# First feed-forward of a two-block transformer kernel: two groups of seven products per column block, seeded PSUM banks, seven raw weight slots

## The chip, the cores and the metric

The kernel runs on 1 core of a Trainium2 chip. The metric is the device time of one execution in microseconds (us): 2477.52 us before the change, the median of 3 runs (2476.24 to 2479.26).

The engines are called PE (TensorE, matrix products), PEld (its weight loads), DVE (VectorE), ACT (ScalarE), POOL (GpSimd, which here only issues DMAs) and SP (SyncE, which here issues the weight loads). They run independently and wait for each other through semaphores.

## The reference, cut to what matters

Two transformer blocks run one after the other on 256 tokens of width 2048. The change touches the feed-forward of the first block:

```
h = rmsnorm(x, norm_ffn)
x = x + (silu(h @ w_gate) * (h @ w_up)) @ w_down      # 2048 -> 5632 -> 2048
```

All is float32. Attention, retention, the merge and the second feed-forward (`w_ffn_up_2`, a causal convolution, `w_ffn_down_2`) are computed by the same kernel and are not changed.

## The kernel before, in words

Work goes in steps. A step is one weight tile of 512 rows by 512 columns (1 MB, held as 128 partitions x 4 x 512), and `STEP` numbers all steps of the program. Each float32 tile is split into two float32r halves, and so is the activation; a product is then three matmuls (hi x hi, hi x lo, lo x hi) for each 128 rows. A step therefore passes through four engines in turn:

- SP loads the tile into a raw slot (line 791). It first waits until the step that used the slot last has been split (`lo_ready`). There are four ring slots and, in the feed-forwards, two more (`raw_more`, line 524).
- ACT copies it to `w_hi` (line 1384). The copy of step t waits until PE has finished step t - 4, because `w_hi` and `w_lo` are rings of four.
- DVE subtracts and writes `w_lo` (line 1917). Both engines call `split(t + LEAD)` with LEAD = 3 in the code of step t.
- PE does the products: 12 matmuls of 512 columns for a product on 128 tokens, 24 for both halves of the tokens (`both`).

The 5632 columns are taken as 11 blocks of 512. Block 0 is done directly. For blocks 1 to 10 the pair of `w_gate` and `w_up` tiles is treated as a 2 x 2 block matrix times the two token halves, and a Winograd form computes it with seven products in place of eight. Row blocks 0 and 1 of the weights go this way (P1 to P7); row blocks 2 and 3 go partly through half-size products (E1, E5, E46, E73) and partly directly (G3, U3). The products that need sums of weight tiles (P5, P6, P7, P4 and the E forms) have their sums made by DVE in the raw slot (`weight_sum`, lines 1874 to 1891), one or two steps ahead.

`ORDER_WIDE` (line 47) is the order of the 17 steps of a block, ORDER_WIDE_LAST that of the last one. D0 to D3 in it are the four column quarters of `w_down` for the block before: its hidden result is turned (transposed) by PE after steps 0 and 1 of the block (TURNS, `hid_turn_half`, line 1209), split again into hi and lo, and multiplied. `hid_turn_half` waits for `hid_ready`, which `gated_sums` (line 2334) gives after multiplying silu(gate) by up on DVE. Before the change, DVE calls it as its first act in step 0 of the next block.

The four quarters of the down product are copied by ACT to `staged` (`stage_quarter`, line 1648) and added to `x` by DMAs that POOL issues with `accum_op=ADD` (line 822). The parts of a block's seven products are combined outside PSUM: ACT copies some banks (`pair_read_by_act`), DVE adds the others (`pair_read_by_dve`).

PSUM has two pairs of banks `acc` and four banks `misc`; `plan_pairs` and `plan_misc_banks` assign them, `plan_weights` assigns the raw slots: each load takes the slot that is released first.

Of the kernel before, what the change touches and what calls it, by code (L numbers as in the profile page):

```python
# [20 lines left out]
C = 4  # L21
# [46 lines left out]
RAW_SLOTS = 6  # L68
# [9 lines left out]
def order_of(ffn, i):  # L78
    if ffn == 1:
        return ORDER_WIDE if i < NF - 1 else ORDER_WIDE_LAST  # L80
    return ORDER_WIDE2_FIRST if i == 1 else ORDER_WIDE2 if i < NF - 1 else ORDER_LAST2

def two_ahead(order):
# [3 lines left out]
    if order is ORDER_WIDE:  # L87
        return "E73", "P7"
# [4 lines left out]
    return ("P7",) if order is ORDER_WIDE_LAST else ()  # L93
# [65 lines left out]
SUM_STAGES = [stage_ for stage_, names_ in PROGRAM if "P1" in names_]  # L159
# [4 lines left out]
S_PHASES = (["rounds1"] if ROUNDS_1 else []) + ["ffn1", "rounds2", "ffn2"]  # L164
# [62 lines left out]
Sum = namedtuple("Sum", "count slot other other_count made name after")  # L227

def plan_weights():


    loads, steps, sums, more_free = [], [], {}, {}
# [56 lines left out]

    def ffn(which, down_weight, a_weight, a_col, b_weight, b_col):  # L290
# [3 lines left out]
        for i in range(1, NF):  # L294
            with_products(order_of(which, i), a_weight, a_col + i * N, b_weight, b_col + i * N, down_weight,
                          (i - 1) * N, RAW_SLOTS)
# [41 lines left out]
    return loads, steps, sums, more_free  # L338

def plan_pairs():  # L340
# [12 lines left out]
    def ffn(which, first):  # L353
        alternate([(f"ffn{which}", 0, "a"), (f"ffn{which}", 0, "b")], first)
        for i in range(1, NF):
            group((f"ffn{which}", i, "sums"), first)
            if "E1" in order_of(which, i):
                for n in range(Q):
                    spare = order_of(which, i) is ORDER_WIDE_LAST and n == 2
# [118 lines left out]
def build(nc, ins, out):  # L478
# [45 lines left out]
    raw_more = place("w_raw_more", [P, RAW_SLOTS - RING, C, N], F32, ph + 40 * KB)  # L524
# [173 lines left out]
    silu_gate_done = sem("silu_gate_done")  # L698
# [9 lines left out]
    loads, steps, sums, more_free = plan_weights()  # L708
    pairs = plan_pairs()

    def raw_tile(slot):
        return raw[:, slot] if slot < RING else raw_more[:, slot - RING]
# [89 lines left out]
    def _(pool):  # L802
# [1063 lines left out]
    def _(dve):  # L1866
# [485 lines left out]
        for k in range(8):  # L2352
# [9 lines left out]
            if k == 3:  # L2362
                wide_sums(1)
# [269 lines left out]
```

## Time and profile before

| | |
|---|---|
| median of 3 runs | 2477.52 us |
| profiled execution, span from first to last instruction | 2474.5 us |
| PE busy | 2463.8 us (100%), 11266 matmuls |
| DVE busy | 2105.3 us (85%) |
| ACT busy | 1519.2 us (61%) |
| POOL busy | 102.3 us (4%) |
| granted TensorE clock, mean | 0.999 |
| first feed-forward, blocks 1 to 10 | about 446 us to 1064 us of the span |

The profiled execution has no time of its own beside its span; the runs' median lies 3.0 us above the span. Matmuls overlap in the pipeline, so the time of one in a row (389 ns) is not its pitch: the pitch is the distance from one start to the next. The same holds for DVE and ACT, by about 0.1 us.

### The profile page before, as it was taken

The numbers are of one execution on the slowest core, as the hardware profiler recorded it, in microseconds if no ns is written. First come the engines' busy times: TensorE is split into PE (matmuls) and PEld (weight loads), VectorE is DVE, ScalarE is ACT, GpSimd is POOL, SyncE is SP. The second block draws the span as 40 slices with busy tenths as digits, with TensorE's granted clock in tenths as the row PEclk, the third lists the DMA queues.
The fourth block names the chain that finished last, engine by engine and source line by source line (L and its number), as shares of the span: only waits on it lengthen the run. The fifth ranks groups of instructions, "written<-read, shape, count | busy, mean of one in ns | idle before, by whom it ended". The sixth has DMA issues, their size and how long they took to land.

```text
span 2474.5 us, 28461 instructions
## 1 busy us (share of the span) xinstructions
PE 2463.8 (100%) x11266; PEld 2040.7 (82%) x11266; DVE 2105.3 (85%) x1724; ACT 1519.2 (61%) x1448; POOL 102.3 (4%) x96
## 2 busy tenths in 40 slices
PE   9999999999999999999999999999999999999998
PEld 7888888888888888888888888888888888888887
DVE  6977667988888888978788777777799999999997
ACT  7655556566666666665565565444566667766666
POOL 0000000000000000000000000000000000000000
PEclk9999999999999999999999999999999999999999
DMA  9536446677777777775455556557557777777775
GB/s 324 186 136 235 139 153 207 216 237 235 236 236 237 235 238 238 213 251 192 151 187 172 185 204 221 176 168 247 173 194 230 232 233 232 230 230 231 229 247 161
DMA packets 262756, 524.57 MB, mean 212 GB/s; under 512 B 9248, under 2 KB 9248, under 8 KB 262368
## 3 DMA queue, kind: packets, MB, share of 16 engines
q1 hardware_dynamic: 238976, 474.56, 55.8%
q0 software_dynamic: 22784, 46.62, 10.3%
q8 instruction: 90, 1.47, 0.2%
q10 hardware_dynamic: 864, 1.57, 0.2%
q14 instruction: 42, 0.34, 0.0%
HBM read 478.67 MB, written 2.10 MB: 194 GB/s over the span
## 4 chain that ended last, share of the span: by engine, by line
PE 99%; DVE 1%; DMA 0%; ACT 0%; issue 0%; SPq 0%; ACTq 0%; DVEq 0%
PE acc L862 23%; PE acc L866 23%; PE acc L864 23%; PE misc L862 6%; PE misc L866 6%; PE misc L864 6%; PE acc L879 1%; PE acc L875 1%; PE acc L877 1%; PE misc L907 1%; PE misc L915 1%; PE misc L875 1%; PE misc L879 1%; PE misc L877 1%; PE misc L998 0%; PE misc L978 0%
## 5 line engine op out<-in xcount | busy, mean ns | idle before, releaser
L1917 DVE TENSOR_TENSOR w_lo<-w_raw,w_hi 128x2048 fp32r<-128x2048 f32 (+1 forms) x473 | 1059.9, 2251 | 152.4 <-ACT w_hi L1384 151.0
L1384 ACT ACTIVATE w_hi<-w_raw 128x2048 fp32r<-128x2048 f32 (+1 forms) x473 | 892.0, 1890 | 345.5 <-PE acc L866 227.6
L862 PE MATMUL acc<-w_hi,xt_hi 128*128 128x512 f32 x1132 | 447.1, 395 | 0.2
L866 PE MATMUL acc<-w_hi,xt_lo 128*128 128x512 f32 x1132 | 441.3, 390 | 0.0
L864 PE MATMUL acc<-w_lo,xt_hi 128*128 128x512 f32 x1132 | 440.6, 389 | 0.0
L862 PEld LDWEIGHTS acc<-w_hi,xt_hi 128*128 128x128 f32 x1132 | 212.6, 188 | 44.7 <-issue 1.8
L866 PEld LDWEIGHTS acc<-w_hi,xt_lo 128*128 128x128 f32 x1132 | 212.4, 188 | 44.8
L864 PEld LDWEIGHTS acc<-w_lo,xt_hi 128*128 128x128 f32 x1132 | 212.7, 188 | 42.9
L1917 DVE TENSOR_TENSOR w_lo<-w_raw_more,w_hi 128x2048 fp32r<-128x2048 f32 (+1 forms) x99 | 221.8, 2240 | 30.1 <-ACT w_hi L1384 30.1
L1384 ACT ACTIVATE w_hi<-w_raw_more 128x2048 fp32r<-128x2048 f32 (+1 forms) x99 | 186.3, 1884 | 57.5 <-DVE w_raw_more L1887 15.8
L1891 DVE TENSOR_TENSOR w_raw<-w_raw 128x2048 f32<-128x2048 f32 x80 | 182.7, 2283 | 0.0
L862 PE MATMUL misc<-w_hi,xt_hi 128*128 128x512 f32 x452 | 178.8, 396 | 0.0
L866 PE MATMUL misc<-w_hi,xt_lo 128*128 128x512 f32 x452 | 176.3, 390 | 0.0
L864 PE MATMUL misc<-w_lo,xt_hi 128*128 128x512 f32 x452 | 176.0, 389 | 0.0
L1387 ACT ACTIVATE staged<-acc 128x1024 f32<-128x1024 f32 x80 | 82.4, 1030 | 118.0 <-PE acc L866 118.0
L862 PE MATMUL acc<-w_hi,h_hi 128*128 128x512 f32 x320 | 126.0, 394 | 0.0
L866 PE MATMUL acc<-w_hi,h_lo 128*128 128x512 f32 x320 | 124.8, 390 | 0.0
L864 PE MATMUL acc<-w_lo,h_hi 128*128 128x512 f32 x320 | 124.6, 389 | 0.0
L862 PE MATMUL acc<-w_hi,ht_hi 128*128 128x512 f32 x320 | 124.6, 389 | 0.0
L866 PE MATMUL acc<-w_hi,ht_lo 128*128 128x512 f32 x320 | 124.5, 389 | 0.0
L864 PE MATMUL acc<-w_lo,ht_hi 128*128 128x512 f32 x320 | 124.5, 389 | 0.0
L835 POOL DMA_DIRECT2D x<-staged x40 | 47.6, 1191 | 1290.5 <-ACT staged L1387 1276.7
(388 smaller groups left out, 4189.8 us busy)
## 6 DMA issues: line engine op xcount, KB each, us to landing
w_raw<-in_w_in SPq DMA_DIRECT2D x132, 1024.0 KB, 5.1
w_raw<-in_w_ffn_up SPq DMA_DIRECT2D x61, 1024.0 KB, 6.6
w_raw<-in_w_ffn_down SPq DMA_DIRECT2D x42, 1024.0 KB, 5.7
x<-staged POOLq DMA_DIRECT2D x80, 512.0 KB, 6.2
w_raw<-in_w_out SPq DMA_DIRECT2D x32, 1024.0 KB, 5.1
w_raw<-in_w_gate SPq DMA_DIRECT2D x32, 1024.0 KB, 6.2
w_raw<-in_w_down SPq DMA_DIRECT2D x32, 1024.0 KB, 7.3
w_raw<-in_w_up SPq DMA_DIRECT2D x27, 1024.0 KB, 5.2
```

The lines of the kernel that those rows point to most:

```text
L835: pool.dma_start(x[:, :, n * N:(n + 1) * N], staged[k][:], accum_op=ALU.add).then_inc(staged_added[k], 16)
L862: nc.tensor.matmul(bank, hi[:, j, :], w_hi[:, t % RING, j, :], start=first and j == 0, stop=False, skip_group_check=shared)
L864: nc.tensor.matmul(bank, hi[:, j, :], w_lo[:, t % RING, j, :], start=False, stop=False, skip_group_check=shared)
L866: end = nc.tensor.matmul(bank, lo[:, j, :], w_hi[:, t % RING, j, :], start=False, stop=last and j == C - 1, skip_group_check=shared)
L875: nc.tensor.matmul(bank, hi[:, j, :], w_hi[:, t % RING, j0 + j, :], start=new and j == 0, stop=False, skip_group_check=True)
L877: nc.tensor.matmul(bank, hi[:, j, :], w_lo[:, t % RING, j0 + j, :], start=False, stop=False, skip_group_check=True)
L879: end = nc.tensor.matmul(bank, lo[:, j, :], w_hi[:, t % RING, j0 + j, :], start=False, stop=True, skip_group_check=True)
L907: end = nc.tensor.transpose(misc[:, banks[j // 2], (j % 2) * S + tok * P:(j % 2) * S + (tok + 1) * P], src[:, tok, j * P:(j + 1) * P], ide ...
L1384: nc.scalar.activation(w_hi[:, t % RING, rows], raw_tile(steps[t].slot)[:, rows], ACT.Copy).then_inc(hi_ready, 1)
L1387: return nc.scalar.activation(dst, src, func, scale=scale, **kw)
L1891: nc.vector.tensor_tensor(mine, other, mine, ALU.subtract).then_inc(sum_ready, 1)
L1917: nc.vector.tensor_tensor(w_lo[:, t % RING, rows], raw_tile(steps[t].slot)[:, rows], w_hi[:, t % RING, rows].bitcast(F32), ALU.subtract).t ...
```

## The change

Row blocks 2 and 3 of the weights now go through a full second group of seven products, Q1 to Q7, like P1 to P7. A block has 18 steps, all products of 12 matmuls except D0 to D3.

- P and Q products of the same number go into the same PSUM bank. The combination happens in PSUM: ACT copies the bank `alpha` into the banks of other results as a start value ("seed", function `seeds`), and PE adds onto it. `set_bits` issues three matmuls once.
- `x` is handled likewise: `seed_x` copies a quarter of `x` into the bank pair before the down product, `x_back` copies the sum back. The DMAs that added `staged` to `x` are gone from this feed-forward.
- There are seven raw slots (`raw_seventh`).
- The weight sums of P5, P6, P7 and Q5, Q6, Q7 are made by DVE, one step ahead (`two_ahead` is empty for the new orders). Those of P4 and Q4 are made by POOL: a DMA of 1 MB from one raw slot onto another with `accum_op=ADD`. The sum that is built up in the slot (form 5, then 6, then 4) reuses the former one.
- DVE calls `gated_sums` of a block in its step D3, behind `split(t + LEAD)`, and no longer in step 0 of the next.
- The load of `final_row` moves behind the last of these DMAs in POOL's queue.

```diff
-ORDER_WIDE = "P1 G3 P3 E1 D0 P5 E5 D1 E46 P6 U3 P7 P2 E73 D2 P4 D3".split()
-ORDER_WIDE_LAST = "P1 G3 E1 D0 P5 E5 U3 E46 P6 D1 E73 P2 P7 P4 P3 D2 D3".split()
+ORDER_TWO = "P1 Q1 P5 Q5 D0 P6 Q6 D1 P7 P3 Q7 Q3 P2 Q2 D2 P4 Q4 D3".split()
+ORDER_TWO_LAST = "P1 Q1 P5 Q5 D0 P6 Q6 D1 P7 Q7 P3 Q3 P2 Q2 P4 Q4 D2 D3".split()
-RAW_SLOTS = 6
+RAW_SLOTS = 7
+FFN_SLOTS = {1: 7, 2: 6}
...
+            release.update({g + "11": at[g + "4"], g + "12": at[g + "7"],
+                            g + "22": max(at[g + "3"], at[g + "6"] - 1, at[g + "7"] - 1),
+                            g + "21": max(at[g + "2"], at[g + "4"])})
+            forms.update({g + "5": (g + "11", g + "12"), g + "6": (g + "11", g + "22"),
+                          g + "7": (g + "12", g + "22"), g + "4": (g + "11", g + "21")})
...
# POOL
-        pool.wait_ge(tile_used, FFN1_T + 1)
+        for i in range(1, NF):
+            for name in ("P4", "Q4"):
+                form = added[STEP[("ffn1", i), name]]
+                pool.wait_ge(lo_ready, form.after + 1)
+                pool.wait_ge(raw_ready[form.other], form.other_count)
+                pool.dma_start(raw_tile(form.slot), raw_tile(form.other), accum_op=ALU.add).then_inc(
+                    t4_added[form.group], 16)
+        pool.wait_ge(lo_ready, more_free[1] + 1)
         load(final_row[:], ins["norm_final"].partition_broadcast(P), row_loaded)
-        for i in range(1, NF):
-            for n in range(Q):
-                group_read(pool, ("ffn1_down", i - 1, n))
-                k = n % 2
-                pool.dma_start(x[:, :, n * N:(n + 1) * N], staged[k][:], accum_op=ALU.add).then_inc(staged_added[k], 16)
-        pool.wait_ge(lo_ready, more_free[1] + 1)
...
# PE
+        def set_bits():
+            for b in range(3):
+                bank_free(b, before["sums1", 1][b])
+                nc.tensor.matmul(misc[:, b, :], xt_hi[:, 0, 0:P], xt_hi[:, 0:2, :], start=True, stop=True)
...
# ACT
+        def seed_x(m):
+            i, n = m // Q + 1, m % Q
+            if i == NF:
+                return
+            pair, count = pairs["ffn1_down", i - 1, n]
+            act.wait_ge(pair_read[pair], count)
+            group_read(act, ("ffn1_down", i - 2, n) if i > 1 else ("down", 3, n))
+            copy(acc[:, pair], x[:, :, n * N:(n + 1) * N]).then_inc(x_seeded, 1)
+
+        def x_back(i, t, n):
+            pair = pair_of(("ffn1_down", i - 1, n))
+            act.wait_ge(tile_used, t + 1)
+            copy(x[:, :, n * N:(n + 1) * N], acc[:, pair]).then_inc(pair_read[pair], 1)
+            if i < NF - 1 or n == 0:
+                seed_x(Q * (i - 1) + n + 1)
+
+        def seeds(i, t, name):
...
+            if name == last_of(order, "P7", "Q7"):
+                act.wait_ge(drained[1], used[1])
+                act.wait_ge(tile_used, t + 1)
+                copy(misc[:, 1, :], alpha).then_inc(gamma_seeded, 1)
+                copy(hid[:, 1, :], alpha, scale[:, 1:2]).then_inc(alpha_copied, 1)
+            for tok, last in enumerate((last_of(order, "P2", "Q2"), last_of(order, "P4", "Q4"))):
+                if name == last:
+                    act.wait_ge(hid_ready, i)
+                    act.wait_ge(tile_used, t + 1)
+                    copy(gate[:, tok, :], misc[:, tok, :], scale[:, tok:tok + 1], ACT.Silu).then_inc(drained[tok], 1)
...
                 split(t + LEAD)
-                products_read(1, i, t, name, gate, hid)
+                seeds(i, t, name)
                 if k in TURNS:
                     hid_hi_half(i - 1, TURNS.index(k))
...
                 if name[0] == "D":
-                    stage_quarter(1, i, t, int(name[1]))
+                    x_back(i, t, int(name[1]))
...
# DVE
                 t = STEP[("ffn1", i), name]
-                if k == 0 and i > 1:
-                    gated_sums(i - 1)
                 if i == NF - 1 and name == "D2":
                     gated_sums(i)
                 split(t + LEAD)
-                results_read(1, i, t, name, gate, hid)
+                if k > 0 and order[k - 1] == "Q7":
+                    second_up(i)
+                if k > 0 and order[k - 1] == "Q3":
+                    first_up(i, t)
+                if i < NF - 1 and name == "D3":
+                    gated_sums(i)
                 if k in TURNS:
                     hid_lo_half(i - 1, TURNS.index(k))
```

## Rows read from the trace of the kernel before

**Rows 1.** The page's first line and first part.
```profile
span 2474.5 us, 28461 instructions
PE 2463.8 (100%) x11266; PEld 2040.7 (82%) x11266; DVE 2105.3 (85%) x1724; ACT 1519.2 (61%) x1448; POOL 102.3 (4%) x96
```

**Rows 2.** The page's fourth part: chain that ended last, shares by engine.
```profile
PE 99%; DVE 1%; DMA 0%; ACT 0%; issue 0%; SPq 0%; ACTq 0%; DVEq 0%
```

**Rows 3.** Windows, one block each: busy us and instructions by engine, clock, DMA share.
```profile
508.10:570.25 62.15, 62.15 (x280) 51.44 (x279) 55.95 (x35) 39.23 (x28) 4.74 (x4) 1.00 0.78 237
570.25:632.41 62.16, 62.16 (x280) 51.45 (x279) 55.96 (x34) 39.24 (x28) 4.77 (x4) 1.00 0.77 237
```

**Rows 4.** Timeline of PE: step P1, the turn behind it, G3, the second turn.
```profile
569.98 0.39 PE L866 MATMUL acc<-w_hi,ht_lo 128*128 128x512 f32 x1
570.21 0.39 PE L862 MATMUL acc<-w_hi,xt_hi 128*128 128x512 f32 x1
...
572.93 0.60 PE L915 MATMUL misc<-ident,hid 128*128 128x128 f32 x4
573.29 0.48 PE L862 MATMUL misc<-w_hi,xt_hi 128*128 128x512 f32 x1
...
578.87 0.60 PE L915 MATMUL misc<-ident,hid 128*128 128x128 f32 x4
```

**Rows 5.** Timeline of ACT from D2's end on (start, us, idle before it).
```profile
624.41 1.03 ACT L1387 ACTIVATE staged<-acc 128x1024 f32<-128x1024 f32 x1 [2.43 <-PE acc L866]
625.34 1.91 ACT L1384 ACTIVATE w_hi<-w_raw_more 128x2048 fp32r<-128x2048 f32 x1
627.20 1.92 ACT L1384 ACTIVATE w_hi<-w_raw 128x2048 fp32r<-128x2048 f32 x1
```

**Rows 6.** Timeline of DVE over the same stretch.
```profile
627.34 2.29 DVE L1917 TENSOR_TENSOR w_lo<-w_raw_more,w_hi 128x2048 fp32r<-128x2048 f32 x1 [3.12 <-ACT w_hi L1384]
629.55 0.75 DVE L1951 SCALAR_TENSOR_TENSOR gate<-misc,rstd,gate 128x512 f32<-128x512 f32 x1
630.21 2.28 DVE L1917 TENSOR_TENSOR w_lo<-w_raw,w_hi 128x2048 fp32r<-128x2048 f32 x1
632.41 1.22 DVE L2338 TENSOR_TENSOR hid<-hid,gate 128x1024 f32<-128x1024 f32 x1
```

**Rows 7.** Timeline of PE: the turn that follows.
```profile
635.10 0.60 PE L915 MATMUL misc<-ident,hid 128*128 128x128 f32 x4
```

**Rows 8.** Groups of DVE and ACT by line and form, 508 to 1010 us.
```profile
L1891 DVE TENSOR_TENSOR w_raw<-w_raw 128x2048 f32<-128x2048 f32 x20 | 45.7, 2285 | 0.0
L1925 DVE TENSOR_TENSOR ht_lo<-misc,ht_hi 128x512 fp32r<-128x512 f32 x16 | 10.9, 681 | 0.0
L1387 ACT ACTIVATE staged<-acc 128x1024 f32<-128x1024 f32 x33 | 34.0, 1030 | 74.3 <-PE acc L866 74.3
L1387 ACT ACTIVATE hid<-acc,rstd 128x512 f32<-128x512 f32 x8 | 5.3, 665 | 0.0
L1659 ACT ACTIVATE gate<-gate 128x512 f32<-128x512 f32 x16 | 10.0, 623 | 9.8 <-DVE gate L1951 9.8
```

**Rows 9.** DMA issues, 508 to 1010 us, KB each, median us to landing.
```profile
q1 hardware_dynamic: 51036, 101.35, 58.1%
q0 software_dynamic: 8820, 17.02, 19.0%
w_raw<-in_w_down SPq DMA_DIRECT2D x23, 1024.0 KB, 6.7
w_raw_more<-in_w_up SPq DMA_DIRECT2D x14, 1024.0 KB, 5.2
```

**Rows 10.** Instructions on `staged`: the adding DMAs' landing, least, median, most.
```profile
DMA to landing us min/median/max: 5.0/6.2/10.6
```

**Rows 11.** DMA queues, 570 to 582 us: one adding DMA, little beside it.
```profile
q0 software_dynamic: 272, 0.52, 25.5%
```

**Rows 12.** Instructions on `final_row`: its load's landing.
```profile
DMA to landing us min/median/max: 4.6/4.7/4.7
```

More of the change, by code:

```diff
@@ L92, in two_ahead @@
         return "P7", "E5", "E73"
-    return ("P7",) if order is ORDER_WIDE_LAST else ()
+    return ()
 def last_of(order, *names):
@@ L158 @@
 UNIT_STEP = {STEP[stage_, name_]: (stage_, name_) for stage_ in UNITS for name_ in pair_order(stage_)}
-SUM_STAGES = [stage_ for stage_, names_ in PROGRAM if "P1" in names_]
+SUM_STAGES = [stage_ for stage_, names_ in PROGRAM if "P1" in names_ and "Q1" not in names_]
 ROUNDS_1 = [r for r in UNIT_ROUNDS if r < 4]
-S_PHASES = (["rounds1"] if ROUNDS_1 else []) + ["ffn1", "rounds2", "ffn2"]
+S_PHASES = (["rounds1"] if ROUNDS_1 else []) + ["ffn1", "ffn1q", "rounds2", "ffn2"]
 def s_phase(stage):
@@ L227 @@
 Sum = namedtuple("Sum", "count slot other other_count made name after")
+Added = namedtuple("Added", "slot other other_count after group count")
 def plan_weights():
-    loads, steps, sums, more_free = [], [], {}, {}
+    loads, steps, sums, more_free, added = [], [], {}, {}, {}
     free = [-1] * RAW_SLOTS
@@ L337, in plan_weights @@
         sums[t] = sums[t]._replace(count=count)
-    return loads, steps, sums, more_free
+    return loads, steps, sums, more_free, added
 def plan_pairs():
@@ L706, in build @@
     before = plan_misc_banks()
-    loads, steps, sums, more_free = plan_weights()
+    loads, steps, sums, more_free, added = plan_weights()
     pairs = plan_pairs()
     def raw_tile(slot):
-        return raw[:, slot] if slot < RING else raw_more[:, slot - RING]
+        return raw[:, slot] if slot < RING else raw_seventh[:] if slot == 6 else raw_more[:, slot - RING]
     def pair_of(key):
@@ L1143, in ffn_iteration @@
                         ready(i - 1)
-                    products(t, both(pair_banks(pair_of(key)), *((ht_hi, ht_lo) if ffn == 1 else (h2_hi, h2_lo))),
-                             between=within and within.get(name))
+                    products(t, both(pair_banks(pair_of(key)), h2_hi, h2_lo), between=within and within.get(name))
                 else:
@@ L1696, in _ @@
                 split(t + LEAD)
-                products_read(1, i, t, name, gate, hid)
+                seeds(i, t, name)
                 if k in TURNS:
                     hid_hi_half(i - 1, TURNS.index(k))
-                silus = ("D2", "D3") if i < NF - 1 else ("D2", "D2")
-                for tok in range(TOK):
-                    if name == silus[tok]:
-                        silu_gate(i, tok)
+                if i == 1 and k == 1:
+                    seed_x(0)
+                if i == NF - 1 and name == "P2":
+                    seed_x(Q * (i - 1) + 2)
+                    seed_x(Q * (i - 1) + 3)
                 if name[0] == "D":
-                    stage_quarter(1, i, t, int(name[1]))
+                    x_back(i, t, int(name[1]))
                 if i == NF - 1 and name == "D2":
@@ L1901, in split @@
                 return
-            if t not in sums and t >= FIRST:
+            if t not in sums and t not in added and t >= FIRST:
                 dve.wait_ge(raw_ready[steps[t].slot], steps[t].count)
@@ L2336, in gated_sums @@
             group_read(dve, ("ffn1", i, "sums"))
-            dve.wait_ge(silu_gate_done, 2 * i)
+            for tok in range(TOK):
+                bank_read(dve, ("sums1", i), tok)
             nc.vector.tensor_tensor(hid[:], hid[:], gate[:], ALU.mult).then_inc(hid_ready, 1)
```

180 lines of the change are left out of this document (144 added, 36 removed).

## The prediction, made before the changed kernel was run

> **What bounds the kernel now.** I read the page's engine shares first: PE is busy 100% of the span, DVE 85%, ACT 61% [rows 1]. The chain that ended last says the same, 99% PE [rows 2]. A share over the whole span hides stages, so next the windows of single blocks of the first feed-forward: a block takes 62.15 us, PE is busy for all of it and DVE for 55.95 [rows 3]. PE never waits there, so a block costs what PE issues, but DVE has only 6.2 us to spare. The timeline of PE gives the pitch: one start follows another by 0.227 us (569.98 to 570.21), and the 12 matmuls of P1 take 2.72 us (570.21 to 572.93) [rows 4]. A step of 24 is then 5.44 us. A block before has seven products of 12, G3 and U3 of 24, E1, E46 and E73 of 12, E5 of 6 and four D of 24: 270 matmuls, 61.2 us. The rest of 62.15, 0.95 us, is the two turns: 0.36 us to the next matmul (572.93 to 573.29) and a slower restart behind it (24 matmuls in 5.58 us, 573.29 to 578.87) [rows 4].
>
> **Part 1: what PE issues.** A block now has 14 products of 12 and four D of 24, 264 matmuls: 6 x 0.227 = 1.36 us less. Ten blocks give 13.6 us; `set_bits` adds 3 x 0.227 = 0.7 us. If nothing else happens the kernel gains 12.9 us. Adding onto a seeded bank is an ordinary matmul without a start, priced at nothing.
>
> **Part 2: the turn of the hidden result.** This is the step that decides. PE turns block i's result behind the next block's P1, and waits for DVE's `gated_sums`. Take as zero the end of D2 on PE. Behind D2 PE has P4 and Q4 (2.72 each), D3 (5.44) and the next P1 (2.72): it wants the turn at 13.6 us.
>
> What must happen until then stands in the order of the code of ACT and DVE. The copy of the next P1's weights is the fourth step behind D2, so it waits for D2's end (ring of four); in the code it also stands behind D2's `x_back` and the `seed_x` of D3.
>
> - In the trace of before D2 ends at about 624.2: ACT starts its one copy at 624.41, 0.2 later, the weights' copy at 625.34, one copy (0.93) further on, and DVE's split starts at 627.34, idle until then for that copy [rows 5, 6].
> - Now there are two copies of 128x1024: 0.2 to 1.23 and, as the second waits for the first, 1.26 to 2.29. The weights' copy starts at 2.2 and ends at 4.1; its pitch is 1.86 (625.34 to 627.20) [rows 5].
> - DVE then has in order: split of P1, sum for P5, split of Q1, sum for Q5, split of P5, `gated_sums`. A split has a pitch of 2.21 (627.34 to 629.55) [rows 6], a sum the same duration (2285 ns) [rows 8]. The sums stand there because they are made one step ahead and the `gated_sums` call stands behind the split of the step three ahead. From 4.15: 5 x 2.2 = 11.0, so 15.15; `gated_sums` takes 1.22 [rows 6] and ends at 16.4.
>
> PE wanted it at 13.6: it waits 2.8 us. DVE is free at 4.15 to start this, as its previous split (D3's) follows from Q2's end: 0.2, silu 0.6, copy 1.9 and split 2.2 end about half a microsecond before D2 does.
>
> The same walk for before gives 627.34, one split, one bank added, another split, `gated_sums` from 632.41 to 633.63, and PE's turn at 635.10 [rows 6, 7]: 1.5 us in hand. There P5 is in sixth place, so no sum stood between. The change takes away that 1.5 us and 2.8 more.
>
> There are nine such transitions, blocks 1 to 9 (block 0's result is gated in the direct steps as before; block 10's is gated at D2 and turned in the middle of D3, with 8.2 us from Q4's end for silu 0.6 and 1.22). 9 x 2.8 = 25.2 us. Behind the wait DVE is further ahead of PE, so I expect no second one: from P1's split to P7's split DVE has 9 splits, 5 sums, `gated_sums` and two halves of `ht_lo` (0.68 each, 0.6 pitch [rows 8]), 33.2 us in one piece, and each split is ready 1 us or more before its step.
>
> The copy into PSUM (`seed_x`) is not in the trace. Nearest by size and source bank is the `staged` copy, 1.03; a 128x512 copy takes 0.67 [rows 8], a 128x2048 one 1.92 [rows 5]. I take 1.03; the ends move the wait to 2.4 and 3.7 us.
>
> **Part 3: DVE and ACT as a whole.** DVE per block: 18 splits and 6 sums at 2.2 = 52.8, two bank adds 1.3, `gated_sums` 1.2, two halves 1.2: 56.5 us, against 55.95 before [rows 3]. PE needs 60.8. So DVE is at 93% and not the bound by its sum. The seeding copies replace the bank adds on it. ACT had 39.2 [rows 3]; four seeds of x (3.7), about two more 128x512 copies (1.2) and one and a half weight copies (2.7) make 46.9. Neither sets the pace; without the slack of Part 2 an extra microsecond on DVE between D2 and the turn would cost one each block.
>
> **Part 4: the fourth forms by DMA.** Four adding DMAs of 512 KB a block go, two of 1 MB come; the bytes moved are the same. POOL's queue is in order: P4's issue waits for P6's split and the load of P21, and behind it stand Q4's issue and, after block 10, `final_row` (4.7 us to land [rows 12]) and three tables, all needed only after four more steps of 5.44. P21 goes into D1's slot, behind D1's split; Q21 behind P7's split, at 37.3 in the clock of Part 2; a load lands 5.2 to 6.7 us later [rows 9], so Q4's DMA is issued at about 42.6 and P4's 2.3 earlier. ACT's copy of Q4 must start by 59.3 if it is not to push `x_back` (copy 1.9, silu 0.65 and D3's copy 1.9 before D2's next end at 63.6). That leaves 16.7 us; Q2's seed and D3's copy are queued behind it on ACT, and DVE and PE behind those.
>
> An adding DMA of 512 KB lands in 5.0 us undisturbed and 6.2 in the median [rows 10]; undisturbed it keeps the DMA engines busy for 25.5% of 12 us = 3.1 us [rows 11]. 1 MB is then 8.1, and two on one queue 8.1 + 6.1 - 2.3 = 11.9 us from Q21's landing; with the median's factor (6.2/5.0) 14.8. I take that: 1.9 us in hand, no cost. The upper bound has the three loads of that time (D2, D3, the next P11) all served first: a load keeps the engines busy 58.1% of 502 us over 101.35 MB, 3.0 us for its 1.05 MB [rows 9], so 11.9 + 9.0 = 20.9, 4.2 us late at each transition, 38 us in all.
>
> A rule bears on this. The Trainium skill, "DMA: Bandwidth & Descriptors", section "Anatomy of one DMA", fits a DMA issued by GpSimd at 2.0 us plus its bytes over 436 GB/s. It gives 3.2 us for 512 KB, and the trace disagrees: 5.0 at the least for an adding one. By the rule 1 MB would take an estimated 4.4 us and the DMA rival below would fall away; by the row it stands.
>
> **Part 5: the loads.** Seven slots hold P11, Q11, P12, Q12, P22, Q22 and one more. The tight one is D1: it takes D0's slot, issued behind D0's split, and its copy must end before DVE has done half an `ht_lo`, a sum, two splits and a sum (9.4 us), so 7.5 us for landing against 5.2 to 6.7 [rows 9]. Hidden; a landing over 8.5 us would cost PE the excess.
>
> **Sum.** 2474.5 - 13.6 + 0.7 + 25.2 = 2486.8 us of span. The median of before lies 3.0 us over its profiled span, so 2489.8, say 2490 us: 0.5% slower. With the seed's ends it runs from 2486 to 2498.
>
> **Rivals.**
> - The DMA sums come late. For: 1 MB adding DMAs next to loads are new, and the longest landing of 512 KB was 10.6 us [rows 10]. Against: the median. It adds up to 38 us; half of that gives 2509.
> - The turn is not late, and the gain of Part 1 stands: 2477.5 - 12.9 = 2464.6. The mechanism: DVE makes the sums for P5 and Q5 in the idle time that it has before P1's split (from half a microsecond before D2's end to 4.15), so that only three splits stand ahead of `gated_sums`: 4.15 + 6.6 + 1.2 = 12.0, 1.6 before PE wants it. It decides if one and a half of the two sums leave the queue. For: both operands should have landed by then, and PE had 1.5 us in hand before [rows 6, 7]. Against: the calls' order as I read it.
> - The wait is about half of mine, 1.3 us a block, and eats the gain: 2476. It decides from 1.4 us a block on: below it the change gains, above it loses.
> - DVE with its 56.5 us keeps the 6.2 us that its waits for ACT cost before [rows 3]: 62.7 a block, 0.55 more than before: 2477.5 + 5.5 + 0.7 = 2484.
>
> **Chances.** Forecast 0.62, late DMA sums 0.10, DVE bound 0.06, half a wait 0.09, no wait 0.13. What a measurement of this kernel can tell from no change is about 0.2% or 5 us. Slower: 0.62 + 0.10 + 0.06 - a little of the last that falls inside 5 us = 0.76; same 0.09; faster 0.15. The range leaves out the no-wait case and the worst DMA case: 2470 to 2512.
>
> **What would show it.** PE should have 11266 - 60 + 3 = 11209 matmuls. Blocks should be 63.6 us apart, with PE idle about 2.8 us before the first turn of each, released by DVE's `gated_sums`, and nowhere else. On DVE two sums must stand between the three splits ahead of `gated_sums`; on ACT two 128x1024 copies between D2's end and the weights' copy. DMAs from one raw slot to another should land within 15 us, and ACT should not wait for them. The forecast is wrong if PE is still at 100%, if its wait sits at D1 or at Q4's weights, or if `gated_sums` ends before P1 does.

## The result and the profile after

The changed kernel takes 2531.91 us (median of 4 runs, 2529.14 to 2534.47), the kernel before 2477.46 beside it: a ratio of 1.022, 95% interval 1.0205 to 1.0234. The direction was forecast, the size was not: 2490 us, 2470 to 2512. The profiled execution has a span of 2527.3 us, 52.8 more than before.

The head of the page of after, and the first line of its chain of waits (share of the span by engine), which answer to [rows 1, 2]:

```profile
span 2527.3 us, 28377 instructions
PE 2471.5 (98%) x11209; PEld 2041.0 (81%) x11209; DVE 2117.6 (84%) x1684; ACT 1592.7 (63%) x1518; POOL 71.6 (3%) x76
...
PE 78%; DVE 10%; DMA 6%; ACT 4%; issue 2%; DVEq 0%; SPq 0%; ACTq 0%; POOLq 0%
```

PE issues the 11209 matmuls that were forecast, yet is idle for 55.8 us (2527.3 - 2471.5) where it was idle for 10.7, and no longer makes up the chain alone. Its waits in after (what waited <- what ended it: us in all, times, longest):

```profile
PE misc L967 <- DVE hid L2497: 24.9, 9, 2.8
PE acc L914 <- DVE w_lo L2059: 17.4, 8, 4.1
PE acc L901 <- DVE w_lo L2052: 2.4, 1, 2.4
PE misc L967 <- DVEq L2469: 2.1, 1, 2.1
```

The first line is the turn, late by 2.8 us in nine blocks, as worked out. The second is D2 waiting for its weights, which was not forecast. The third is not in the feed-forward. The fourth is the first turn behind block 0.

PE in after, at D2 and at the turn of the same block (start, us, line, operation, idle before); this is the longest of D2's eight waits, which run from 0.8 us to 4.1:

```profile
630.32 0.77 PE L914 MATMUL acc<-w_hi,ht_hi 128*128 128x512 f32 x1 [4.13 <-DVE w_lo L2059]
630.89 0.63 PE L916 MATMUL acc<-w_lo,ht_hi 128*128 128x512 f32 x1
...
633.02 0.62 PE L914 MATMUL acc<-w_hi,ht_hi 128*128 128x512 f32 x1
633.45 0.42 PE L916 MATMUL acc<-w_lo,ht_hi 128*128 128x512 f32 x1
633.71 0.40 PE L918 MATMUL acc<-w_hi,ht_lo 128*128 128x512 f32 x1
...
653.89 1.08 PE L967 MATMUL misc<-ident,hid 128*128 128x128 f32 x4 [2.76 <-DVE hid L2497]
```

DVE's `gated_sums`, which that turn waits for, and the turn of the block before it on PE:

```profile
652.62 1.22 DVE L2497 TENSOR_TENSOR hid<-hid,gate 128x1024 f32<-128x1024 f32 x1
```
```profile
584.20 0.66 PE L967 MATMUL misc<-ident,hid 128*128 128x128 f32 x4 [2.76 <-DVE hid L2497]
```

Windows of after (us, busy time and count of PE, PEld, DVE, ACT, POOL, granted clock, DMA share, GB/s): one block from turn to turn, then four microseconds at the turn that starts it, at D2 and at the turn that ends it.

```profile
584.20:653.89 69.69, 62.80 (x272) 51.27 (x273) 56.85 (x30) 46.55 (x35) 1.68 (x2) 0.98 0.67 211
...
584.00:588.00 4.00, 3.80 (x21) 3.25 (x22) 4.00 (x4) 2.69 (x3) 0.00 (x0) 1.00 0.00 0
...
630.00:634.00 4.00, 3.68 (x10) 2.94 (x11) 4.00 (x5) 3.76 (x3) 0.00 (x0) 0.57 0.68 213
...
654.00:658.00 4.00, 4.00 (x13) 3.33 (x14) 4.00 (x3) 2.40 (x2) 0.00 (x0) 0.58 0.00 0
```

This block takes 69.7 us, the longest of eight; from turn to turn they take 65.8 to 69.7, 67.7 in the mean (62.15 before [rows 3], 63.6 forecast). At 630 and 654 us the granted clock is 0.57 or 0.58: part of the time at the lower level, 1.2 GHz. The seven pitches from 630.32 to 633.45 take 3.13 us; at 0.227 [rows 4] they take 1.59. So where the clock falls, a wait costs its length and about 1.5 us more. It does not fall behind every wait. Over the four microseconds behind the start it is 0.57 to 0.67 at eight of the nine turns and 1.00 at one, 584.20, whose wait is as long; of D2's eight waits only the one of 4.13 us is followed by less than 1.00 (0.60), those of 2.66 and 3.24 are not. The account over the span: 45.1 us more idle time, 12.9 less for 57 matmuls, and PE's busy time higher by 7.7 in spite of these, so 20.6 us of low clock and late starts (what a wait adds to PE's busy time at full clock too: a matmul of 0.39 us has none behind it to overlap with, where the pitch is 0.227): 45.1 + 20.6 - 12.9 = 52.8.

Why D2 is late. POOL's two adding DMAs, SP's load of D2's weights, then ACT and DVE in after:

```profile
608.65 0.85 POOL L872 DMA_DIRECT2D w_raw<-w_raw  x1 [62.12 <-DMA w_raw<-in_w_gate]
611.28 0.83 POOL L872 DMA_DIRECT2D w_raw<-w_raw  x1 [1.79 <-DMA w_raw<-in_w_gate]
```
```profile
609.72 0.37 SPq L842 DMA_DIRECT2D w_raw_more<-in_w_down  x1
```
```profile
625.87 1.91 ACT L1481 ACTIVATE w_hi<-w_raw_more 128x2048 fp32r<-128x2048 f32 x1 [6.56 <-DMA w_raw_more<-in_w_down]
```
```profile
627.88 2.29 DVE L2059 TENSOR_TENSOR w_lo<-w_raw_more,w_hi 128x2048 fp32r<-128x2048 f32 x1 [7.25 <-ACT w_hi L1481]
```

The load is issued at 609.72 and lands 16.1 us later, where a load took 5.2 to 6.7 before [rows 9]. PE waits 4.1 us for it, so a landing of 12 us would have been in time. The queues in after from 612 to 616 us (packets, MB, share of the 16 DMA engines; q0 holds POOL's DMAs, q1 the loads); then, from 510 to 1060, the loads of D2 or D3 into the `raw_more` slots and the adding DMAs onto the ring slots (KB each, median us to landing):

```profile
q0 software_dynamic: 80, 0.66, 103.6%
q1 hardware_dynamic: 32, 0.07, 4.9%
```
```profile
w_raw_more<-in_w_down SPq DMA_DIRECT2D x7, 1024.0 KB, 14.3
...
w_raw<-w_raw POOLq DMA_DIRECT2D x7, 1024.0 KB, 13.5
```

For four microseconds the load moves 0.07 MB. The sums themselves land in 8 to 15 us, as forecast; what they displace is the loads beside and behind them.

### The profile page after: what moved, and what is told of

The parts are those of the page before. It is cut to its first block, busy times and chain, and to the rows that moved or that the text cites. A ratio compares the mean times of both kernels' runs of the same rounds, so it can differ in the third digit from the quotient of the medians.

```text
span 2527.3 us, 28377 instructions
## 1 busy us (share of the span) xinstructions
PE 2471.5 (98%) x11209; PEld 2041.0 (81%) x11209; DVE 2117.6 (84%) x1684; ACT 1592.7 (63%) x1518; POOL 71.6 (3%) x76
## 4 chain that ended last, share of the span: by engine, by line
PE 78%; DVE 10%; DMA 6%; ACT 4%; issue 2%; DVEq 0%; SPq 0%; ACTq 0%; POOLq 0%
PE acc L914 20%; PE acc L918 20%; PE acc L916 20%; DVE w_lo L2059 6%; PE misc L914 4%; PE misc L918 4%; PE misc L916 4%; ACT w_hi L1481 2%; DMA w_raw_more<-in_w_down 2%; DMA w_raw<-in_w_down 2%; PE misc L967 1%; PE misc L959 1%; DVE w_raw L2033 1%; DVE w_raw_more L2033 1%; ACT x L1484 1%
## 5 line engine op out<-in xcount | busy, mean ns | idle before, releaser
L2059 DVE TENSOR_TENSOR w_lo<-w_raw,w_hi 128x2048 fp32r<-128x2048 f32 x457 | 1034.2, 2274 | 169.8 <-ACT w_hi L1481 169.3
L1481 ACT ACTIVATE w_hi<-w_raw 128x2048 fp32r<-128x2048 f32 x457 | 867.9, 1906 | 341.5 <-PE acc L918 184.3
L2059 DVE TENSOR_TENSOR w_lo<-w_raw_more,w_hi 128x2048 fp32r<-128x2048 f32 (+1 forms) x103 | 230.7, 2243 | 41.7 <-ACT w_hi L1481 41.5
L1481 ACT ACTIVATE w_hi<-w_raw_more 128x2048 fp32r<-128x2048 f32 (+1 forms) x103 | 193.3, 1882 | 89.5 <-DVE w_raw_more L2033 22.0
L914 PE MATMUL misc<-w_hi,xt_hi 128*128 128x512 f32 x412 | 162.2, 394 | 0.2 <-DVE w_lo L2059 0.2
L918 PE MATMUL misc<-w_hi,xt_lo 128*128 128x512 f32 x412 | 160.5, 390 | 0.0
L916 PE MATMUL misc<-w_lo,xt_hi 128*128 128x512 f32 x412 | 160.4, 389 | 0.0
L2033 DVE TENSOR_TENSOR w_raw<-w_raw 128x2048 f32<-128x2048 f32 x66 | 150.7, 2284 | 0.1
L914 PE MATMUL acc<-w_hi,ht_hi 128*128 128x512 f32 x320 | 126.2, 394 | 17.7 <-DVE w_lo L2059 17.4
L914 PE MATMUL acc<-w_hi,s_hi 128*128 128x512 f32 x240 | 94.4, 393 | 0.0
L918 PE MATMUL acc<-w_hi,s_lo 128*128 128x512 f32 x240 | 93.5, 390 | 0.0
```

Of the source, the lines that this page charges most:

```text
L914: nc.tensor.matmul(bank, hi[:, j, :], w_hi[:, t % RING, j, :], start=first and j == 0, stop=False, skip_group_check=shared)
L916: nc.tensor.matmul(bank, hi[:, j, :], w_lo[:, t % RING, j, :], start=False, stop=False, skip_group_check=shared)
L918: end = nc.tensor.matmul(bank, lo[:, j, :], w_hi[:, t % RING, j, :], start=False, stop=last and j == C - 1, skip_group_check=shared)
L1481: nc.scalar.activation(w_hi[:, t % RING, rows], raw_tile(steps[t].slot)[:, rows], ACT.Copy).then_inc(hi_ready, 1)
L2033: nc.vector.tensor_tensor(mine, other, mine, ALU.subtract).then_inc(sum_ready, 1)
L2059: nc.vector.tensor_tensor(w_lo[:, t % RING, rows], raw_tile(steps[t].slot)[:, rows], w_hi[:, t % RING, rows].bitcast(F32), ALU.subtract).t ...
```

## The experiments

Times are medians; ratios, with their 95% interval, are to the kernel before.

**e1_gate_first**: the turn is fed one split earlier.

```diff
+                if i < NF - 1 and name == "D3":
+                    gated_sums(i)
                 split(t + LEAD)
-                if i < NF - 1 and name == "D3":
-                    gated_sums(i)
```

> Edit: in step D3, DVE calls gated_sums ahead of split(t + LEAD), so that the sum for Q5 and the split of P5 stand behind it. Chain theory: one loop sets the 69.7 us of a block. It runs from D2's end over x_back, seed_x, the copy and split of P1, DVE's unbroken queue to the split of P3, the load of D2's weights (16 us), its copy and its split, back to D2. The 2.8 us wait at the turn lies inside that loop as slack, so taking it away gives nothing: 2525 to 2535 us, PE no longer waits at the turn, and its wait at D2 grows from 4.1 to about 8 us. Rival, additive: each wait costs its own length, so 9 x (2.8 of wait + 1.6 of slower matmuls behind it) = 39 us go: 2493 us, wait at D2 still about 4 us.

2526.5 us, ratio 1.0199 (1.0184 to 1.0214). PE's waits in e1:

```profile
PE misc L967 <- DVE ht_lo L2067: 22.4, 9, 2.9
PE acc L914 <- DVE w_lo L2059: 22.0, 9, 4.0
```

The first turn is on time, and the second waits in its place: both use one bank, which DVE frees with the first half of `ht_lo`, and that stands behind the same splits and sums. The turn is bound by DVE's queue and not by one call in it. D2's wait grew from 17.4 to 22.0 us in all, though the longest stayed at 4.0, where the expectation had about 8. The time is the chain theory's; that PE would not wait at the turn was wrong.

**e2_no_sums** leaves the adding DMAs out (P4 and Q4 use tiles without their sums), **e3_dve_sums** has DVE make these sums, **e4_small_packets** makes each in four DMAs.

```diff
 # e2, e3: POOL
-                pool.dma_start(raw_tile(form.slot), raw_tile(form.other), accum_op=ALU.add).then_inc(
 # e3: P4 and Q4 planned like the other forms of DVE
-            if name in ("P4", "Q4"):
...
-            elif name in forms:
+            if name in forms:
 # e4: POOL
+                for c in range(C):
+                    pool.dma_start(raw_tile(form.slot)[:, c], raw_tile(form.other)[:, c], accum_op=ALU.add).then_inc(
```

> Edit: the 1 MB adding DMAs of P4 and Q4 are left out (their products are taken with unsummed tiles); everything else stays. Contention theory: D2's weights land late only because the adding DMAs hold the DMA engines; without them the load lands in 5 to 8 us, PE does not wait at D2, and the loop over the turn (63.7 us plus about 1.6 of slower matmuls behind its wait) sets the block: 2477 + 9 x (65.3 - 62.15) - 1 = about 2494 to 2505 us. Rival, slot: D2's load is issued too late because of the slot that it takes; it still lands too late without the adding DMAs, PE waits over 3 us at D2, and the time stays above 2520 us.

> Edit: the sums of P4 and Q4 are made by DVE (two more tensor_tensor of 2.2 us in each block, one step ahead), no adding DMA. Contention theory: as without any sum, D2's load lands in 5 to 8 us; DVE has 60.9 us of work in a block and 4.6 us of waiting for ACT behind D2, 65.5 us a block: 2495 to 2510 us. Rival, the DMAs are worth their price since DVE is the bound: 2525 us or more with DVE over 95% busy in the stage.

> Edit: each 1 MB adding DMA becomes four of 256 KB, one for each 128 rows, so that a partition's run is 2 KB, like that of a weight load, and no longer 8 KB. The same bytes are moved. Packet theory: the load of D2 gets 5 to 11% of the DMA engines beside the adding DMAs because theirs are the larger packets (7.3 KB mean against 2 KB); at equal packets it gets near half, lands in 8 to 10 us, PE waits little at D2, and the time is 2495 to 2508 us. Rival, saturation: the DMA engines have the same work in that stretch, so D2's load lands as late (14 us or more) and the time stays within 1% of 2532.

e2 took 2507.5 us, 1.0121 (1.0106 to 1.0136); e3 2511.11, 1.0139 (1.0124 to 1.0154); e4 2630.4, 1.0621 (1.0603 to 1.0639). The times of e2 and e3 lie 2.5 and 1.1 us above the ranges of the contention theory, e4's far outside both of its own. PE's waits in e2, and then the loads of D2 or D3 into the `raw_more` slots there, from 510 to 1060:

```profile
PE misc L960 <- DVE hid L2490: 24.8, 9, 2.8
PE misc L960 <- DVEq L2462: 2.1, 1, 2.1
```
```profile
w_raw_more<-in_w_down SPq DMA_DIRECT2D x7, 1024.0 KB, 6.0
```

Without the DMAs these loads land in 6.0 us and D2 never waits; the turn's wait is as in after. So the adding DMAs cost 2531.9 - 2507.5 = 24 us, and it is D2's: the span falls by 25.4, of which 17.4 are its waits and 7.0 PE's busy time (2471.5 - 2464.5). e2 is also the forecast's own case, in which the sums cost nothing: its span of 2501.9 stands 15.1 over the forecast's 2486.8. The waits of the turns are the forecast's (24.8 for 25.2); the low clock (0.57 to 0.66 behind seven of the nine, 1.00 behind two) and late starts make 13.6 (PE's busy time 2464.5 less 2463.8 - 12.9), and the first turn 2.1.

e4 bears the contention out for the load: its share beside the adding DMAs is again what it was in before, and it lands in 7.7 us. The queues in before from 605.5 to 608 us, then in e4 from 633 to 640:

```profile
q0 software_dynamic: 148, 0.30, 65.1%
q1 hardware_dynamic: 163, 0.33, 39.7%
```
```profile
q0 software_dynamic: 432, 0.79, 68.3%
q1 hardware_dynamic: 524, 1.04, 40.2%
```

The adding DMAs move more slowly in e4 as well, so the packets' size and this pace are not told apart. The time was missed for another reason. POOL in e4:

```profile
630.73 2.63 POOL L873 DMA_DIRECT2D w_raw<-w_raw  x3 [50.68 <-DMA w_raw<-in_w_gate]
639.54 2.60 POOL L873 DMA_DIRECT2D w_raw<-w_raw  x3 [6.17 <-issue]
647.32 0.87 POOL L873 DMA_DIRECT2D w_raw<-w_raw  x1 [5.19 <-issue]
```

It issues three and then stands for 6.17 us, waiting for nothing that the profile shows. From 510 to 1060 us q0 has 8064 packets for 14.68 MB, where after has 2304 for 16.78; that their number holds POOL back is not shown. The sums came late, and PE waited for their products' weights 98.8 us in all.

**f5_turn_no_sums, f6_d2_first, f7_turn_d2, f8_turn_dve.** In f5, f7 and f8 the turn is fed earlier still: `gated_sums` in Q4's step, the first halves of `ht_hi` and `ht_lo` ahead of P1's split call. f5 has it without the sums, f8 with DVE's sums, f7 with the DMAs. f6 and f7 put D2's load ahead of those of P21 and Q21.

```diff
 # f5, f7, f8: DVE (on ACT hid_hi_half likewise)
+                if i < NF - 1 and name == "Q4":
+                    gated_sums(i)
+                if k == 0:
+                    hid_lo_half(i - 1, 0)
                 split(t + LEAD)
-                if i < NF - 1 and name == "D3":
-                    gated_sums(i)
 # f6, f7: the plan of the loads
+            if name == "P2" and order is ORDER_TWO:
+                need("D2")
```

> Edit: the adding DMAs are left out as before (products of P4 and Q4 with unsummed tiles), and the turn is fed earlier: DVE calls gated_sums at Q4, ahead of that step's split; at P1 ACT copies the first half of the turned result ahead of its weights' copy, and DVE subtracts it ahead of its split. In the run with gated_sums moved alone the wait went to the second turn, because both halves share a bank that DVE frees behind two splits and a sum. Theory: turn and D2 together are all that was lost; with both gone a block costs what PE issues (60.8 us), and the clock does not fall: 2477 - 13 = 2464 us, up to 2470 if the second turn still waits half a microsecond. Rival: DVE with 56.5 us in a block or ACT's longer queue becomes the bound: 2480 us or more.

> Edit: only the order of loads: D2's weights are loaded ahead of P21 and Q21 (blocks 1 to 9), so that this load has landed before the adding DMAs start; these start some 5 us later. The late turn stays. Theory: the load was late because it met the adding DMAs; it now lands in 5 to 7 us, PE no longer waits at D2, and the time is that of the run without sums, 2500 to 2512 us. Rival: the stretch is full whatever the order, so the sums or D3's weights land late in its place and PE waits there: 2520 to 2535 us.

> Both edits, earlier turn and D2's load first, with the sums by DMA: the result is that of the reference. Theory: both waits go: 2464 to 2472 us, 0.2 to 0.5% faster than before the change. Rival: with blocks of 61 us in place of 70 the sums have less time (16.7 us from Q21's landing in a block of 63.6, some 4 us less by the later issue) and ACT waits for Q4's: 2480 to 2510 us.

> Earlier turn, and the sums of P4 and Q4 on DVE, no adding DMA; the result is that of the reference. DVE has 60.9 us of work in a block, PE 60.8. Theory: DVE becomes the bound, with some waiting for ACT behind D2 that it cannot make up: 62 to 65 us a block, 2477 to 2502 us. Rival: DVE runs without gaps and the gain stands, 2466 us.

| | us | ratio (95%) | PE's longest sums of waits |
|---|---|---|---|
| f5 | 2486.47 | 1.0039 (1.0025 to 1.0054) | D0 for `ht_lo` 10.2, second turn 4.0 |
| f6 | 2522.94 | 1.0186 (1.0171 to 1.0201) | first turn 36.0, none at D2 |
| f7 | 2525.34 | 1.0190 (1.0173 to 1.0207) | second turn 17.7, weights of the late sums 14.2 |
| f8 | 2496.72 | 1.0080 (1.0064 to 1.0095) | second turn 12.4, D0 9.1 |

f5 and f6 took the times of their rivals, f8 lies in its theory's range, f7 above both of its own. In f6 the load goes first and is on time, the sums are late in its place, and ACT, which waits for them, hands the lateness on to `x_back` and the turn. ACT's waits in f6:

```profile
ACT w_hi L1483 <- DMA w_raw<-w_raw_more: 27.9, 5, 6.7
...
ACT w_hi L1483 <- DMA w_raw_more<-w_raw_more: 21.5, 4, 6.3
```

Two adding DMAs and the loads of that stretch do not fit between Q21's landing and D2 in either order. f5, with neither named wait, is still 22 us above 2464.6, the time by the count of matmuls: by the spans, 15.6 us more idle time of PE than before (2484.5 - 2458.2 against 10.7) and 7.3 us of late starts (2458.2 less 2450.9), at a clock of 1.00 in these blocks.

**g1 to g4** take two copies (2.06 us) from between D2's end and P1's copy on ACT. g1 is without the sums, g2 has them by DVE, g3 has P4's by one DMA and Q4's by DVE, g4 is g3 with D2's load first.

```diff
 # ACT
                 split(t + LEAD)
+                if i < NF - 1 and order_of(1, i)[k - 1] == "D2":
+                    x_back(i, t - 1, 2)
```

> Leaves out the weight sums of P4 and Q4, has the turn fed earlier as in f5, and places ACT's copies x_back and seed_x of D2 behind the weights' copy of the next P1 instead of ahead of it (two copies, 2.06 us). Theory 'DVE's queue from D2's end to D0': in f5 DVE stood idle 4.27 us behind D2 for P1's copy, and then worked without a break until the second ht_lo half for which D0 waited 1.1 us and the turn 0.5 us. With the copy 2.06 us earlier both waits go (10.2 + 4.0 us of PE's idle time, and about 6 us of low clock and late starts behind them): 2464 to 2473 us, PE waits under 4 us in all, at D0 and the turn none. Rival 'PE's own issue and the clock are the rest, the wait at D0 is only where slack ends': the time stays within 4 us of f5, 2483 to 2490. Second rival, that x_back now is late: D3 waits for its seed, as it stands behind a copy of 1.9 us; the bank pair is freed 2 us later, D3's matmuls wait up to 1 us a block, 2475 to 2485.

> As g1, but the sums of P4 and Q4 are made by DVE (nothing left out). f8, without the later x_back, took 2496.7 us with DVE busy 60.4 of 63.7 us a block. Theory 'DVE's queue from D2's end': the 2.06 us that DVE gets back behind D2 come off the period until it meets DVE's own work, 60.4 us plus what idle remains (about 2.2 us): 62.6 against 63.7, so 8 to 12 us less, 2484 to 2489. Rival 'DVE full': the idle only moves to another place of the block and the period stays at 63.5 or more: 2494 to 2499.

> As g1, but P4's weights are summed by one adding DMA of 1 MB and Q4's by DVE (nothing left out). Theory of contention: one adding DMA keeps the DMA engines for about 8 us instead of 15 and P21 lands earlier than Q21, so D2's weights land 8 to 11 us after their issue instead of 16 and D2 is not late; DVE has one sum (2.2 us) less than in g2. Between g1 and g2: 2472 to 2483 us, faster than or equal to the kernel before. Rival: even one adding DMA in 8 KB packets holds back the load behind it for its whole duration, D2's load lands after 12 us or more, and PE or ACT waits for it or for the sum in most blocks: 2490 to 2505.

> As g3, and the load of D2's weights stands ahead of the loads of P21 and Q21 in the queue of loads (nothing left out). If the load behind the adding DMA still costs in g3, this takes it away: 2470 to 2482, and 5 us or more below g3. If g3 has no wait for D2, the sums only come later here: equal to g3 or up to 10 us slower (in f6 the same move turned 17.4 us of waits for D2 into 36 us at the turn).

g1 2487.43 us, 1.0040 (1.0025 to 1.0055); g2 2499.05, 1.0088 (1.0073 to 1.0103); g3 2495.8, 1.0066 (1.0049 to 1.0083); g4 2490.98, 1.0053 (1.0038 to 1.0068). The first theory fell: g1 gains nothing on f5. g1, g2 and g3 took the times of their rivals; g4 is 4.8 us below g3 but misses its range by 9. DVE's timelines, first f5 and then g1:

```profile
567.30 2.29 DVE L2054 TENSOR_TENSOR w_lo<-w_raw,w_hi 128x2048 fp32r<-128x2048 f32 x1 [4.27 <-ACT w_hi L1474]
569.70 1.23 DVE L2492 TENSOR_TENSOR hid<-hid,gate 128x1024 f32<-128x1024 f32 x1
```
```profile
565.88 2.29 DVE L2056 TENSOR_TENSOR w_lo<-w_raw,w_hi 128x2048 fp32r<-128x2048 f32 x1 [2.32 <-ACT w_hi L1474]
570.29 1.23 DVE L2494 TENSOR_TENSOR hid<-hid,gate 128x1024 f32<-128x1024 f32 x1 [2.12 <-ACT gate L1477]
```

DVE's idle time only went from the copy to the silu ahead of `gated_sums`. In g3 one adding DMA still brings the loads of D2 or D3 into the `raw_more` slots to 11.5 us in the median (6.0 in e2), but D2 waits only 1.1 us in all.

**h1 to h4** put that idle time to use (`gated_sums` behind Q1's split), **i1 and i2** in addition move the sum for P6 behind the second half of `ht_lo`. h1 and i2 are without the sums, h2 and i1 as g4, h3 as g3, h4 as g2.

```diff
 # DVE, h1 to i2
                 split(t + LEAD)
+                if i < NF - 1 and name == "Q4":
+                    gated_sums(i)
 # DVE, i1 and i2 (the sum left out of split)
                 if k == 1:
                     hid_lo_half(i - 1, 1)
+                    weight_sum(STEP[("ffn1", i), "P6"])
```

> Leaves out the weight sums of P4 and Q4, as g1. One more edit: DVE calls gated_sums behind the split of Q1's weights (and the sum for P5 ahead of it) instead of ahead of them. In g1 DVE stood idle 2.12 us a block there for ACT's silu of Q4's bank, then worked without a break until D0's second ht_lo half, for which PE waited 1.0 us. Theory 'DVE's unbroken queue from Q4's end to D0 is the bound': DVE does 4.4 us of other work in that wait, ht_lo comes 2.1 us earlier, the waits of PE at D0 (9.1 us) and at the second turn (4.4 us) go, and with them about 7 us of PE's late restarts: 2464 to 2472 us, faster than before, the gain of the fewer matmuls seen at last. Rival 'the turn's own chain': gated_sums ends 2.2 us later than in g1, about 573.7 against a turn at 577.2; if the turn needs more than 3.5 us behind it, PE's wait only moves to the first turn: 2482 to 2490.

> As g4 (P4's sum by one adding DMA, Q4's by DVE, D2's load ahead of P21 and Q21, nothing left out), with gated_sums behind the split of Q1's weights. In g4 DVE's wait for silu was 0.91 us a block, PE's waits 10.3 us at D0 and 6.6 at the second turn. Theory of the unbroken queue: 0.9 us a block less, 9 us, and some of the late restarts: 2474 to 2483 us. If the kernel is bound by the late sum of P4 (DVE idle 1.7 to 2.0 us for it): no change, 2487 to 2492.

> As h2, with the loads in the order of the change (D2's behind P21 and Q21). By the theory of contention D2's load and the sums differ from h2 by as much as g3 did from g4 (2495.8 against 2491.0): 2478 to 2490. If D2's load decides in most blocks, no gain against g3: 2493 to 2498.

> As g2 (all sums by DVE, nothing left out), with gated_sums behind the split of Q1's weights. g2 had DVE waiting 10.7 us for silu and 16.4 us for weights' copies, and PE waiting 11.8 at the second turn and 10.2 at D0. Theory of the unbroken queue: 1.2 us a block off, 10 to 14 us: 2484 to 2490, no lower since DVE has 60.4 us of work in a block of 60.8. Rival 'DVE full': 2494 to 2500.

> As h2 (nothing left out), and DVE makes the sum for P6 behind D0's split and the second half of ht_lo, not ahead of both. In h2 the one wait of PE that is left in each block is D0's for that half: 1.14 us, 11.4 in all, while the sum for P6 (2.2 us) stands ahead of it. Theory 'only the order of DVE's queue up to D0 is left': ht_lo comes 2.2 us earlier, 1.1 before PE wants it; the split of P6 stays where it was (591 in the clock of h2, when P6 is wanted at 591 to 592), so no wait takes its place: 2466 to 2473 us, faster than the kernel before. Rival 'something else again takes its place': P6's split is late by what PE gained, and the time stays at 2479 to 2484.

> As h1 (leaves out the weight sums of P4 and Q4), with the same move of the sum for P6. Theory of DVE's order: D0's wait (11.4 us) goes: 2465 to 2472, the size of the gain that the count of matmuls gives (2464.6) less the single wait of 2.1 us at the first turn. Rival as for i1: 2478 to 2483.

| | us | ratio (95%) |
|---|---|---|
| h1 | 2482.92 | 1.0024 (1.0014 to 1.0033) |
| h2 | 2483.26 | 1.0025 (1.0016 to 1.0035) |
| h3 | 2486.01 | 1.0039 (1.0024 to 1.0054) |
| h4 | 2487.00 | 1.0046 (1.0029 to 1.0063) |
| i1 | 2483.99 | 1.0028 (1.0017 to 1.0038) |
| i2 | 2481.86 | 1.0021 (1.0012 to 1.0029) |

h2, h3 and h4 gained 7.7, 9.8 and 12.1 us, about what DVE had waited for silu (11.5, 12.5 and 10.7 us in g4, g3 and g2); h3 and h4 lie in their ranges, h2 at the edge of its own. h1 gained 4.5 us of the 15 to 23 expected; i1 and i2 gained nothing to speak of. h1, i1 and i2 took the times of their rivals. Each wait that goes is replaced: PE's waits in h1, then in i2, within the first feed-forward:

```profile
PE acc L907 <- DVE ht_lo L2064: 11.4, 10, 1.2
```
```profile
PE acc L907 <- DVE w_lo L2058: 11.0, 20, 0.9
```

In h1 D0 waits for `ht_lo`; in i2 P6 and D1 wait for their weights, as long in all. The reason, as far as the traces show it, stands in three windows of i2: a block from P1's split to the next, and its two parts, up to the split that D1 waited for and behind it (columns as above).

```profile
564.78:627.21 62.43, 61.32 (x274) 50.19 (x273) 56.95 (x30) 46.34 (x36) 0.00 (x0) 1.00 0.58 204
564.78:597.49 32.71, 31.75 (x143) 25.67 (x141) 31.24 (x17) 23.77 (x20) 0.00 (x0) 1.00 0.36 128
597.49:627.21 29.72, 29.58 (x131) 24.52 (x132) 25.71 (x14) 22.56 (x17) 0.00 (x0) 1.00 0.83 287
```

DVE's two waits in the first part:

```profile
577.38 0.69 DVE L2066 TENSOR_TENSOR ht_lo<-misc,ht_hi 128x512 fp32r<-128x512 f32 x1 [0.36 <-ACT ht_hi L1477]
579.18 4.49 DVE L2058 TENSOR_TENSOR w_lo<-w_raw,w_hi 128x2048 fp32r<-128x2048 f32 x2 [1.11 <-ACT w_hi L1474]
```

In the first part DVE works 31.24 of 32.71 us; the rest, 0.36 + 1.11, it waits for ACT, which waits for the turn. PE has only 31.75 us there, so it waits 1 us. In the second part DVE has 4.0 us to spare and can't use them: a split is made at most three steps ahead of PE. h2 and h4 agree: they give DVE one and two sums of 2.2 us a block more than h1, for P4 and Q4 in the second part, and take only 0.3 and 4.1 us longer in all ten blocks. No run took work from DVE in the first part, so this reading is argued and not shown by an experiment. No version that makes all the sums beats the kernel before; the best, h2, is 0.25% slower. Not tried: `hid_hi_half` behind the weights' copy on ACT together with i1's order, which might take away the 1.11 us of DVE.

## Why the prediction was wrong

**Part 1** held in its count, 11209 matmuls. Of the 12.9 us PE's busy time shows 7.8 in h1, where the clock stays at 1.00 behind the waits (2463.8 to 2456.0); late starts behind new waits take the rest. The gain never shows in the time, for the reason under Part 3.

**Part 2** held in its mechanism and its size: nine waits of 2.8 us, released by `gated_sums`, 24.9 in all against 25.2. DVE's row of `gated_sums` stands at 652.62 to 653.84, and the turn at 653.89. Two things were left out. The wait was priced at its length alone; the clock mostly falls behind it, and the mis-sized term is 2.8 us, which measured 4.3 in the mean (13.6 us more over nine waits in e2). The Trainium skill, "TensorE: Matmul & The Clock Gate", section "HAM oscillation — how this bites in real kernels", tells of a kernel whose TensorE restarts at the low clock behind each wait for a DMA; the trace agrees in part: the clock fell behind eight of nine turns in after (0.58 at 653.89), but behind only one of D2's eight waits for its load. And "behind the wait DVE is further ahead of PE, so I expect no second one" was true only beside that wait: with the turn on time, PE waits at D0, P6 or D1 in h1 and i2.

**Part 3** counted DVE over a block (56.5 us; 56.95 in i2) and took 93% as room. The shares of a block's two parts decide: 31.24 of 32.71 in the first, 25.71 of 29.72 in the second. The rival in which DVE keeps idle time and a block costs 62.7 (2484 us, a chance of 0.06) comes nearest to where the kernel lands once the two named waits are cured, 62.4 us and 2482 to 2483. The rival of 2464.6 ("the turn is not late") was none: with the turn on time, the same queue is late at D0, P6 or D1.

**Part 4** is the step that failed. It asked whether loads delay the sums, and found them in time: the medians are 13.5 and 13.1 us, the bound was 14.8, and ACT waits for a sum twice, 7.0 us in all. It did not ask what they do to a load queued behind them; the rival of late sums (2509 us) had the contention, but the wrong side of it late. In its place the runs showed D2's load late by up to 4.1 us, 17.4 in all, which costs 24 us of the time (e2). The time exceeds the forecast's 2489.8 by 42 us; Part 2's restarts are 14 of the rest. In the trace of before the adding DMAs had packets of 1.9 KB (8820 for 17.02 MB [rows 9]), in after of 7.3 KB (2304 for 16.78 MB from 510 to 1060 us), and the load's share beside them fell from 39.7% to 4.9%; e2, e4 and f6 show the load on time without the DMAs, with small packets, or ahead of them. The Trainium skill, "DMA: Bandwidth & Descriptors", section "Queues, rings and completion order", says that each DMA engine takes turns between its queues packet by packet; if the packets of the profile are those of the page, a larger one holds the engine longer. The runs agree in the direction, not in strict turns: 80 packets against 32 in one window.

**Part 5** named D1 as the one tight load. It was D2's, issued between the two adding DMAs; "a landing over 8.5 us would cost PE the excess" was the right rule, put to the wrong load (for D2's it begins at 12 us).

The sum failed in a last way: a wait that is taken away gives its length back only if no other stands close behind it. D2's came off whole in e2. The turn's did not: D2's end starts P1's copy, from there DVE's queue runs (from 571.91 in after, with one gap of some 0.1 us) to the split that frees D2's slot (609.7), and the load, the copy and the split lead to D2's next matmul. The path over the late turn, on which the profile's chain runs, is longer than this queue by no more than that gap; so e1 and f7 moved waits and gained 5 and 7 us.

## What to carry to other kernels

- Ask of a new transfer not only when it lands but what is queued behind it on the same DMA engines: here two adding DMAs took the landing of the loads beside them from 6.0 to 14.3 us in the median, and that cost 24 us, as much as the wait that had been looked for.
- Where work is made only a few steps ahead, compare each engine's load with the bound's over the stretch that the lead can even out, not over a whole block: 91% of a block (56.95 of 62.43 us) was 96% of one part and 87% of the other, and waits taken away in the full part came back one step later.
- Price a wait of the bounding engine with its restart, from the runs' own rows: 2.8 us cost 4.3 in the mean. Look at more than one wait for it: of waits as long, some had the lower clock behind them and some had not.

## What the runs showed of the hardware

- Waits of PE of 2.8 us at the turn were followed, over four microseconds, by a granted clock of 0.57 to 0.67 in eight of nine cases in after and 0.57 to 0.66 in seven of nine in e2, and of 1.00 in the others. D2's waits in after left it at 1.00 up to 3.24 us; the one of 4.13 us was followed by 0.60. Where it fell, some seven matmuls had a pitch of 0.43 us in place of 0.227. Waits of 1.1 us (f5, h1) left it at 1.00. In f7 two of eight waits of 2.0 to 2.1 us at the second turn had 0.58 and 0.65 behind them, the others 1.00. What decides between equal waits is open.
- A 1 MB adding DMA from SBUF to SBUF landed in 8.3 to 13.5 us (medians by slot) and, while two were under way, left the loads 4.9% of the DMA engines (612 to 616 us); beside three adding DMAs of 256 KB in e4 the loads had 40.2% (633 to 640 us).
- In e4 POOL stood 6.17 us behind three adding DMAs of 256 KB.
